# Strassen's product in the second layer's feed-forward too, with four small moves around it

### What is the reference?

```python
def squared_relu_mlp(h, w1, w2):
    return jnp.square(jax.nn.relu(h @ w1)) @ w2

for layer in range(DEPTH):                      # DEPTH = 2, D_FF = 4096
    need_ctx = layer < DEPTH - 1
    ...                                         # four mixers of 256 columns each, then w_out
    x = x + mod_l[5] * squared_relu_mlp(modulate(x, norm2_g[layer], mod_l[3], mod_l[4]),
                                        w_ff1[layer], w_ff2[layer])
    if need_ctx:
        ctx = ctx + mod_c[5] * squared_relu_mlp(...)
```

### Which lines change?

`ST_LAYERS` now holds both layers, so that the second layer takes the path of the first, with halves of 256 tokens. The cast that `after_unit(("ff1", l, q, 0))` issues on ScalarE comes later in its program. Both late relus of the first unit are issued at its start. The bias table `e2` is cleared by GpSimd instead of VectorE. The four first squares of the next norm wait for single steps of the last Strassen unit instead of for all of it.

```diff
--- before.py
+++ after.py
@@ -43,7 +43,7 @@
 DEPTH = 2
 UC = 256
 GRID = 64
-ST_LAYERS = (0,)
+ST_LAYERS = (0, 1)
 ST_CHUNKS = 8
 ST_STEPS = 7
 
@@ -876,6 +876,8 @@
 
         @block.gpsimd
         def _(pool):
+            nc.gpsimd.memset(e2[:, :, :, :], 0.0).then_inc(ls(0, "e2_zero"), 1)
+
             def hgrn(l):
                 last = l == DEPTH - 1
                 g = lambda name: ls(l, "HG_" + name)
@@ -961,6 +963,9 @@
                     if u[0] == "outB":
                         pool.wait_ge(lo_done, LO_PARTS * s)
                     low(s)
+                if u == ("ff2", 0, ST_CHUNKS - 1, 2):
+                    pool.wait_ge(st_done, 2 * ST_STEPS * (st_no["st", 0, ST_CHUNKS - 1, 0] + 1))
+                    nc.gpsimd.memset(e2[:, :, :, :], 0.0).then_inc(ls(1, "e2_zero"), 1)
                 if u[0] == "ff1" and u[1] in ST_LAYERS:
                     _, l, q, j = u
                     if j == 0 and q:
@@ -1710,23 +1715,23 @@
                     for j in range(2):
                         u = ("ff1", l, q, j)
                         parts = list(H_ORDER)
+                        if u in SEG_MAJOR:
+                            for c in chunks_of(u)[2:]:
+                                relu(l, q, j, c)
                         for ct in range(2):
                             cs = [c for c in chunks_of(u) if c[0] == ct]
                             for i, c in enumerate(cs):
-                                if not (u in SEG_MAJOR and c in chunks_of(u)[:2]):
+                                if u not in SEG_MAJOR:
                                     relu(l, q, j, c)
                                 if i < len(cs) - 1 and h_squares(l, q, j, parts[0]) < h_squares(l, q, j, ("T1", "T3")[ct]):
                                     h_high(l, q, j, parts.pop(0))
                             while parts and len(parts) > (5 if ct == 0 else 0):
                                 h_high(l, q, j, parts.pop(0))
-                            if ct == 0 and j == 0:
-                                for b in range(3) if q == 0 else range(3, ST_STEPS):
+                            if j == 0 and (q == 0 or ct == 0):
+                                for b in range(3) if q == ct == 0 else range(3, ST_STEPS):
                                     block_high(("st", l, q, 0), b)
-                            if ct == 0 and j == 1 and q == 0:
-                                for b in range(3, ST_STEPS):
-                                    block_high(("st", l, q, 0), b)
-                        if j == (1 if q == 0 else 0):
-                            after_unit(("ff1", l, q, 0))
+                            if j == 1 and ct == (1 if q == 0 else 0):
+                                after_unit(("ff1", l, q, 0))
                     if st_units(l, q) == 2:
                         for b in range(ST_STEPS):
                             block_high(("st", l, q, 1), b)
@@ -1736,11 +1741,11 @@
                             block_high(("st", l, q + 1, 0), b)
                 if l < DEPTH - 1:
                     lambdas(l + 1)
-                    for k in range(4):
-                        act.wait_ge(st_out, 2 * ST_STEPS * (st_no["st", l, ST_CHUNKS - 1, 0] + 1))
-                        if k >= 2:
-                            act.wait_ge(*upto(l + 1, "acc1", k - 1))
-                        nc.scalar.activation(nsq[:, min(k, 1), :], xT[:, k, :], ACT.Square).then_inc(ls(l + 1, "sq1"), 1)
+                    for i, k in enumerate((1, 3, 0, 2)):
+                        act.wait_ge(st_out, 2 * ST_STEPS * st_no["st", l, ST_CHUNKS - 1, 0] + 11 + i)
+                        if i >= 2:
+                            act.wait_ge(*upto(l + 1, "acc1", i - 1))
+                        nc.scalar.activation(nsq[:, min(i, 1), :], xT[:, k, :], ACT.Square).then_inc(ls(l + 1, "sq1"), 1)
                     u = ("ff2", l, ST_CHUNKS - 1, 2)
                     after_unit(u)
                     squares(l + 1, 1, 2, u)
@@ -2283,14 +2288,6 @@
                 dve.wait_ge(small_exp, EXPS["dots", l])
                 link(V.tensor_tensor(lams[:, 0:1], lams[:, 3:4], lams[:, 2:3], ALU.subtract))
                 link(V.tensor_scalar(nlam[:, :], lams[:, 0:1], -lam_init, None, ALU.add))
-                if l:
-                    clear_bias(l)
-
-            def clear_bias(l):
-
-                link(V.memset(e2[:, :, :, :], 0.0))
-                V.memset(small[:, 18:19], 0.0).then_inc(ls(l, "e2_zero"), 1)
-
             def accumulate(l, which, k, end):
 
                 dve.wait_ge(*upto(l, f"sq{which}", k + 1))
@@ -2365,8 +2362,6 @@
                                 if j == 0:
                                     for n in range(3) if q == 0 else (3,):
                                         st_sum(dve, V, first, n)
-                                elif q == 0:
-                                    st_sum(dve, V, first, 3)
                                 continue
                             for name in ("T2", "T3", "T4"):
                                 h_sum(l, q, j, name)
@@ -2374,6 +2369,8 @@
                             if j == 0:
                                 for name in ("T3", "T4", "B22"):
                                     h_low(l, q, j, name)
+                                if q == 0:
+                                    st_sum(dve, V, first, 3)
                                 continue
                             st_add_back(first, 0)
                             h_low(l, q, j, "T3")
@@ -2392,8 +2389,8 @@
                 if l < DEPTH - 1:
                     u = ("ff2", l, ST_CHUNKS - 1, 2)
                     cs = chunks_of(u)
+                    accumulate(l + 1, 1, 1, T)
                     add_back(u, 5, l, cs=cs[:2])
-                    accumulate(l + 1, 1, 1, T)
                     accumulate(l + 1, 1, 2, T)
                     add_back(u, 5, l, cs=cs[2:])
                     accumulate(l + 1, 1, 3, T)
@@ -2902,8 +2899,6 @@
                 if k >= 2:
                     accumulate(0, 1, k - 1, T)
             accumulate(0, 1, KT - 1, T)
-            clear_bias(0)
-
             def first_tables():
 
                 first_parameters()
```

### What did one profiled run look like?

How to read it: one execution, slowest core, us unless ns; L and a number is a source line. 1 busy time by engine, 2 the same in 40 slices (tenths; PEclk the granted TensorE clock), 3 DMA queues, 4 the chain that set the end, 5 groups by cost and what they waited for, 6 DMA issues and landing times.

```text
span 2226.1 us, 32561 instructions
## 1 busy us (share of the span) xinstructions
PE 2033.6 (91%) x13084; PEld 1725.1 (77%) x13084; DVE 1229.5 (55%) x2133; ACT 816.0 (37%) x1402; POOL 804.2 (36%) x639
## 2 busy tenths in 40 slices
PE   5899898989999889999999988998999888999998
PEld 3778786777887679888999867777787777778777
DVE  4555447846865756666667654545857755121122
ACT  2333324434444423333333333323454464232231
POOL 0231203012841265555565223223024523444452
PEclk9899898999999999999999989999999989999999
DMA  8320010452521121122212123010342312322322
GB/s 263 80 65 20 20 39 20 133 134 61 164 77 57 39 76 58 42 73 76 76 57 67 48 48 76 20 39 20 96 121 96 114 57 76 95 95 88 101 78 74
DMA packets 170695, 169.12 MB, mean 76 GB/s; under 512 B 29409, under 2 KB 159537, under 8 KB 170417
## 3 DMA queue, kind: packets, MB, share of 16 engines
q1 hardware_dynamic: 169744, 163.89, 24.3%
q10 hardware_dynamic: 800, 3.15, 0.4%
HBM read 159.15 MB, written 2.10 MB: 72 GB/s over the span
## 4 chain that ended last, share of the span: by engine, by line
PE 60%; DVE 15%; POOL 8%; ACT 6%; DMA 5%; issue 4%; SPq 2%; DVEq 0%; ACTq 0%; POOLq 0%
PE gp L1023 34%; POOL fb_lo L927 5%; PE sp L1282 3%; DMA raw<-in_w_ff 3%; PE sp L1433 3%; POOL wlo L915 2%; PE gp L1319 2%; PE gp L1077 2%; PE tp L1299 2%; SPq L833 1%; DVE nsq L2356 1%; DVE small L2559 1%; PE sp L1273 1%; PE gp L1047 1%; PE op L1319 1%
## 5 line engine op out<-in xcount | busy, mean ns | idle before, releaser
L915 POOL TENSOR_TENSOR wlo<-raw,whi 128x512 fp32r<-128x512 f32 x326 | 443.9, 1393 | 1030.3 <-ACT whi L1611 1030.1
L1023 PE MATMUL gp<-xhi,whi 128*128 128x512 f32 (+1 forms) x1416 | 518.8, 366 | 53.2 <-DVE xlo L2245 22.8
L1023 PE MATMUL gp<-xhi,wlo 128*128 128x512 f32 (+1 forms) x1416 | 504.9, 357 | 0.0
L1023 PE MATMUL gp<-xlo,whi 128*128 128x512 f32 (+1 forms) x1408 | 503.5, 358 | 0.0
L1023 PEld LDWEIGHTS gp<-xhi,whi 128*128 128x128 f32 x1416 | 276.0, 195 | 101.2 <-ACT nsq L1681 25.8
L1023 PEld LDWEIGHTS gp<-xhi,wlo 128*128 128x128 f32 x1416 | 274.8, 194 | 39.6
L1023 PEld LDWEIGHTS gp<-xlo,whi 128*128 128x128 f32 x1408 | 274.3, 195 | 38.7 <-issue 1.6
L1611 ACT ACTIVATE whi<-raw 128x2048 fp32r<-128x2048 f32 (+2 forms) x86 | 159.1, 1850 | 218.4 <-PE gp L1023 127.5
L927 POOL TENSOR_TENSOR fb_lo<-raw,fb_hi 128x512 fp32r<-128x512 f32 x105 | 144.9, 1402 | 118.6 <-ACT fb_hi L1704 118.6
L2873 DVE SCALAR_TENSOR_TENSOR xT<-gp,mods,xT 128x512 f32<-128x512 f32 (+1 forms) x78 | 52.6, 681 | 171.8 <-PE gp L1023 159.8
L2559 DVE TENSOR_REDUCE small<-sp 128x1 f32<-128x768 f32 (+4 forms) x120 | 90.1, 793 | 49.6 <-PE sp L1282 49.5
(11 more groups left out here) (432 smaller groups left out, 4182.6 us busy)
## 6 DMA issues: line engine op xcount, KB each, us to landing
raw<-in_w_ff SPq DMA_DIRECT2D x63, 1024.0 KB, 5.4
raw<-in_w_mod SPq DMA_DIRECT2D x48, 1024.0 KB, 5.2
raw<-in_w_in SPq DMA_DIRECT2D x20, 1024.0 KB, 5.3
raw<-in_w_in SPq DMA_DIRECT2D x24, 256.0 KB, 4.6
bias<-e SPq DMA_DIRECT2D x96, 32.0 KB
raw<-in_w_out SPq DMA_DIRECT2D x12, 256.0 KB, 2.8
xin<-in_x ACTq DMA_DIRECT2D x1, 2048.0 KB, 9.8
raw<-in_w_out SPq DMA_DIRECT2D x16, 128.0 KB, 3.5
```

The source lines that it names most:

```text
L915: nc.gpsimd.tensor_tensor(wlo[:, s % 2, ks, :], raw[:, index[splits[s]] % 2, ks, :], whi[:, s % 2, ks, :].bitcast(F32), ALU.subtract)\
L1023: mm = pe.matmul(out, lhs, rhs, start=(i == 0 and j == 0), stop=(i == end - 1 and j == 2))
```

### What were the times without the change?

| what | value |
|---|---|
| median of 3 runs | 2224.37 us (2220.41 to 2231.46) |
| profiled execution | 2227.97 us, span 2226.1 us |
| PE busy | 2033.6 us (91%), 13084 matmuls |
| DVE busy | 1229.5 us (55%) |
| ACT busy | 816.0 us (37%) |
| POOL busy | 804.2 us (36%) |
| chain that ended last | PE 60%, DVE 15%, POOL 8%, ACT 6%, DMA 5% |

### What was predicted before the run?

A loop of transfers, roundings and GpSimd work, not TensorE, was to set the second layer's feed-forward pace: 2224 + 90 (seven repeats) - 13 (relu wait) - 2 (other moves) = 2299 us; stated 2298 us, range 2260 to 2330.

### What happened to the run time?

Run time went up by 4.6%.

The kernel after takes 2327.15 us (median of 4 runs, 2323.59 to 2333.96) against 2224.88 us for the kernel before in 4 runs beside it: a ratio of 1.0458, 95% interval 1.0434 to 1.0481. It is 102 us slower.

The account below looks back on a forecast made before the run.

Parts of the forecast that it names:

- a ring of two weight slots: Second layer's feed-forward: loop of transfer, rounding and GpSimd work sets the pace, some 58 us a chunk against 45.1 us.
- the four small moves: Forecast gains: 13 us from the later rounding in the first layer, 2 us from cleared table, relus and earlier squares.
- The arithmetic saving: Second layer's feed-forward: TensorE's work falls from 45.1 to 42.5 us, 2.6 us a chunk, 21 us in eight.
- the narrower hidden parts: In the first layer's loop of 59.4 us only these get narrower in the second layer, about 1 us.
- the ends of the stage: Second layer's feed-forward: the first and last chunk were said to change little.
- seven repeats: Second layer's feed-forward: 7 repeats of the loop were said to cost about 90 us.
- a relu's wait of 14.5 us: First layer's feed-forward: rounding moved behind the next relu removes most of TensorE's 14.5 us wait, booked as 13 us.
- the prediction's own sum: Whole kernel: terms added to 2299 us, while the stated forecast was 2298 us.
- the strongest counter-argument: Second layer's feed-forward: loop's parts overlap, TensorE still bounds the stage, 2224 - 21 - 14 = 2189 us; faster given 0.09.

### Why was the prediction right, and where it was off?

**The main cause: a ring of two weight slots, not TensorE.** In each chunk of 512 hidden columns the weights pass through two slots. A slot is released by GpSimd's last read of it, the next weights land in it, ScalarE rounds them, GpSimd takes the rest, and only then can the next blocks be worked on that release the next slot. The prediction said that this loop, hidden in the first layer behind some 66 us of TensorE a chunk, would set the second layer's pace at about 58 us, where the plain stage took 45.1 us. The trace after shows 58.4 us a chunk, and three kernels with work left out show the cause. With two of the three matmuls of each weight tile left out of the product with `w_ff1`, 15 us of the 42.5 us of TensorE's work a chunk, the kernel took 2332 us (one run), no less than the 2327 us of the kernel after. With GpSimd's subtractions on the Strassen blocks cut to a thirty-second and TensorE's work left whole, it took 2267 us. With `w_ff1` loaded to an eighth, and the work of every engine the same, the loop went from 58.4 to 54.9 us. Strassen in the second layer is the whole loss: the four small moves without it took 2221.94 us. Whether a third slot, or another order of the casts and relus on ScalarE, would have opened the ring was not tried.

**The arithmetic saving did not show.** At full clock, 168 matmuls of 256 columns in place of 96 of 512 save 2.6 us of TensorE a chunk. In the kernel after TensorE was busy 46.6 us a chunk (233.06 us in five chunks) at a mean granted clock of 0.89, more than the 45.1 us it had for a chunk before: after its waits the narrow matmuls started every 0.21 us for some time, not every 0.12. Per chunk Strassen adds 14 roundings, 14 subtractions and eight in-place sums of weight blocks, four on GpSimd and four on VectorE, whose size does not depend on the number of tokens. The first layer has 768 tokens to hide them behind, the second 512.

**Why the loop could be read before the run, and the luck in it.** In the first layer GpSimd's rows held the same chain: from the first block of one chunk to the point where the next chunk's could begin took 59.4 us. Less 1 us for the narrower hidden parts (the squared relus of the tokens, rounded and summed for the Strassen steps), that gave 58; measured 58.4. It held because the links are dependences (a slot released, a landing, a cast, a split), which do not run faster when TensorE goes away. The closeness is in part luck. The same stretch, up to the end of GpSimd's sum, took 2069.80 - 2013.00 = 56.8 us in the kernel after, 2.6 us less and not 1; then 1.6 us passed before the next blocks began, because ScalarE's block roundings stood behind the last hidden tile's roundings. That wait was not in the forecast, and the two differences nearly cancel.

**Mis-sized: the ends of the stage.** The prediction gave 90 us to seven repeats and next to nothing to the first and last chunk. From the first block of the second `st` unit of chunk 1 to that of chunk 8 the kernel after took 2299.73 - 1896.52 = 403.2 us; seven chunks before took 7 x 45.1 = 315.7 us, so the repeats cost 87.5 us, as forecast. The stage as a whole grew by 103.4 us (366.9 to 470.3). The other 16 us are its ends. The rows fit this, though no run tested it: in the last chunk GpSimd stood idle for 9.2 us before that block, waiting for a rounding, and 19.7 us followed from it to the end of the stage, in which the seven blocks are prepared with no matmuls of a next chunk to cover them.

**Mis-sized: the small moves.** The prediction took 15 us off for them, 13 of these for a relu's wait of 14.5 us in the first layer's feed-forward. Alone, the moves changed the kernel by a ratio of 0.9979 (0.9957 to 1.0000), some 4 us. The wait did fall, from 14.5 to 4.1 us, but new waits of 7.5 us for the adding back of products stood in that stage (0.5 us before), and the stage went from 482.5 to 476.9 us: 5.6 us and not 13. The step that failed was to book a removed wait as time. What else differs between the profiles is not the moves: the second layer's mixers took 479 us at a mean granted clock of 0.96 in the kernel before and 485 us at 0.94 with the moves, but 485.8 us at 0.94 in a kernel without them, too. In the profile of the kernel after, everything ahead of the second layer's feed-forward gave 1.0 us. The two errors, 13 us in the stage (16 at its ends, less 2.5 in its repeats) and 14 us for the moves, make 27 of the 29 us between 2298 and 2327 us; one more is the prediction's own sum, which gives 2299.

**What the strongest counter-argument missed.** It let the loop's parts overlap once TensorE no longer held them back, for 2189 us. They cannot: each waits for the one before. Even with the ring shortened the second layer would not have gained. With the block subtractions cut it still took 49.4 us a chunk against 45.1 us before, because TensorE waits at the turn from the product with `w_ff1` to the Strassen steps for relu, square, sums and roundings of the last tile (7.9 us from the last matmul of the one to the third step of the other). Loading `w_ff1` to an eighth as well left it at 49.7 us. In the first layer, with 768 tokens a tile, the profile after lists no wait of TensorE on that split of hidden parts between 790 and 1270 us.

**The parts do not add up.** Strassen in both layers without the small moves took 2347.56 us, 20 us more than with them, though they are worth only about 4 us by themselves. The cast in its old place puts a landing ahead of a relu that is a link of the ring, and each chunk took 61.2 us instead of 58.4.

### What carries over to other kernels?

Before a scheme that trades matmuls for preparation is extended to a smaller operand, look for its ring in the stage that already has it: follow the release of one buffer through landing, rounding and splitting to the next release of the same buffer, leave out only the gaps in which it waits for TensorE, and compare that length with TensorE's work per chunk where it is to go. Here 59 us against 42.5 us told the loss within a few us a chunk. Count the first and last chunk by themselves. A move that removes a short wait in a stage with slack can be worth several times as much in one that runs on the ring, and a wait removed is not yet time gained.

### What did the runs show of the hardware?

- VectorE's small sums slow down beside GpSimd. From the timeline of VectorE in the kernel after, one sum of hidden parts with GpSimd idle, and three while GpSimd split weights and then summed a block (2062.65 to 2069.80):

```profile
2059.40 0.42 DVE L2317 TENSOR_TENSOR nsq<-nsq 128x256 f32<-128x256 f32 x1
...
2065.78 4.30 DVE L2317 TENSOR_TENSOR nsq<-nsq 128x256 f32<-128x256 f32 x3
```

0.42 us for the one against 1.50 us for the first and 1.48 us for the last of the three, where GpSimd's instructions took 1.44 us each. The Trainium skill ("SBUF — State Buffer", section "SBUF: two separate sides") says that a VectorE instruction with two SBUF inputs and a GpSimd instruction that reads SBUF want the same port pair, which one of them holds for its whole instruction. The trace agrees: these sums lasted about as long as one GpSimd instruction.

- A transfer of an eighth of the size took 2.1 us instead of 5.3 us to land; both were issued from SyncE. The Trainium skill ("DMA: Bandwidth & Descriptors", section "Anatomy of one DMA — SWDGE (gpsimd) path") fits 2.0 us plus bytes over 436 GB/s for transfers issued from GpSimd, by which 128 KB would take 2.3 us and 1 MB 4.4 us as estimates. The small one agrees within 0.2 us; the large one took a microsecond longer here, and the measurement stands.

- After a pause TensorE's narrow matmuls cost nearly double for some microseconds. In the chain of the kernel after, behind the wait that ended at 2070.96:

```profile
2074.93 0.20 PE sp L1128
2075.14 0.12 PE sp L1126
```

0.21 us each until 2075, 0.12 us from then on. The granted clock was 0.50 from 2070.90 to 2075.00 and 1.00 from 2075.10 to 2079.80: 1.2 GHz, then 2.4 GHz. The matmuls already ran at 0.21 us when TensorE took up work at 2065.92, after a wait of 5.6 us. In the kernel before, with this stage plain and without such waits, the window from 1960 to 2060 us had a clock of 1.00. With a third of TensorE's work left out the mean over two chunks fell from 0.90 to 0.73, and the kernel was no faster.

- The mean granted clock of a stage differs between executions whose program is the same up to there: the second layer's mixers took 479.0 us at 0.96 and 485.8 us at 0.94 in the two kernels without the moves. A single pair of profiles does not tell a change of 6 us there.
